# Feed-forward gate and up products by Strassen's scheme of halves, with down in a phase of its own

**Trace summary.** How to read it: one execution, slowest core, us unless ns; L and a number is a source line. 1 busy time by engine, 2 the same in 40 slices (tenths; PEclk the granted TensorE clock), 3 DMA queues, 4 the chain that set the end, 5 groups by cost and what they waited for, 6 DMA issues and landing times.

```text
span 3285.2 us, 38177 instructions
## 1 busy us (share of the span) xinstructions
PE 3034.4 (92%) x15147; PEld 2486.3 (76%) x15147; DVE 1635.2 (50%) x2124; ACT 1071.7 (33%) x1553; POOL 365.2 (11%) x365
## 2 busy tenths in 40 slices
PE   6889999999979879999999998999987999999996
PEld 5767777777757657888888876788766788888885
DVE  3555575674674453333333345555645455444545
ACT  3531542532532352111111124555743222112212
POOL 2210210200221200000000001333411000000000
PEclk8999999999989889999999999999988999999998
DMA  3222212212222542111111113333234211111112
GB/s 124 77 92 62 82 59 66 90 52 78 86 86 95 185 147 90 45 57 51 38 45 61 48 58 132 102 123 119 101 115 147 71 55 53 38 45 60 48 38 96
DMA packets 218919, 264.31 MB, mean 80 GB/s; under 512 B 11154, under 2 KB 175264, under 8 KB 218800
## 3 DMA queue, kind: packets, MB, share of 16 engines
q1 hardware_dynamic: 199472, 201.41, 19.2%
q0 software_dynamic: 13520, 44.48, 4.0%
q10 hardware_dynamic: 5808, 16.79, 1.8%
HBM read 201.77 MB, written 60.88 MB: 80 GB/s over the span
## 4 chain that ended last, share of the span: by engine, by line
PE 81%; DVE 9%; DMA 3%; ACT 3%; issue 2%; POOL 1%; SPq 0%; ACTq 0%; DVEq 0%
PE PS L321 28%; PE PS L606 19%; PE PS L344 19%; PE PS L1382 2%; PE PS L1348 1%; PE PS L1285 1%; PE PS L1274 1%; PE PS L2556 1%; DMA sb_branch<-u_scratch 1%; PE PS L1764 1%; PE PS L2543 1%; PE PS L1262 1%; PE PS L1441 1%; PE PS L1263 1%; DVE hL L404 1%
## 5 line engine op out<-in xcount | busy, mean ns | idle before, releaser
L606 PE MATMUL PS<-hH,w_H 128*128 128x512 f32 x1072 | 457.1, 426 | 40.0 <-DVE w_L L306 21.6
L606 PE MATMUL PS<-hH,w_L 128*128 128x512 f32 x1072 | 428.8, 400 | 0.0
L606 PE MATMUL PS<-hL,w_H 128*128 128x512 f32 x1072 | 427.5, 399 | 0.0
L321 PE MATMUL PS<-hH,w_H 128*128 128x512 f32 x1344 | 416.1, 391 | 8.9 <-DVE w_L L306 8.9
L321 PE MATMUL PS<-hL,w_H 128*128 128x512 f32 x1344 | 415.3, 390 | 0.0
L321 PE MATMUL PS<-hH,w_L 128*128 128x512 f32 x1344 | 414.8, 390 | 0.0
L306 DVE TENSOR_TENSOR w_L<-w_raw,w_H 128x1024 fp32r<-128x1024 f32 x192 | 239.5, 1249 | 315.5 <-ACT w_H L301 314.1
L1888 DVE TENSOR_TENSOR ffn_sum<-ffn_sum,PS 128x1024 f32<-128x1024 f32 x176 | 214.7, 1220 | 300.7 <-PE PS L344 300.7
L321 PEld LDWEIGHTS PS<-hH,w_H 128*128 128x128 f32 x1344 | 252.1, 188 | 63.6 <-issue 9.7
L321 PEld LDWEIGHTS PS<-hH,w_L 128*128 128x128 f32 x1344 | 253.1, 188 | 53.0
L321 PEld LDWEIGHTS PS<-hL,w_H 128*128 128x128 f32 x1344 | 253.1, 188 | 53.0
(11 more groups left out here) (395 smaller groups left out, 4548.8 us busy)
## 6 DMA issues: line engine op xcount, KB each, us to landing
w_raw<-in_w_in SPq DMA_DIRECT2D x63, 512.0 KB, 4.2
u_scratch<-unit_staged SPq DMA_DIRECT2D x50, 512.5 KB, 4.6
w_raw<-in_w_up SPq DMA_DIRECT2D x44, 512.0 KB, 3.7
w_raw<-in_w_ffn_gate SPq DMA_DIRECT2D x22, 512.0 KB, 3.7
w_raw<-in_w_ffn_up SPq DMA_DIRECT2D x22, 512.0 KB, 3.7
down_raw<-in_w_ffn_down SPq DMA_DIRECT2D x11, 1024.0 KB, 4.9
down_raw<-in_w_down SPq DMA_DIRECT2D x11, 1024.0 KB, 5.1
u_scratch<-unit_staged_f SPq DMA_DIRECT2D x21, 512.0 KB, 4.2
```

Source lines behind the costliest of these rows:

```text
L321: mm = e.matmul(PS[:, bank + half, :], w[:, k, :], x[:, k - x0, half * HALF:(half + 1) * HALF], start=(i == 0 and j == 0), stop=(i == len( ...
L606: mm = e.matmul(PS[:, f.bank(o, half), :], w[:, k0 + k, :], x[:, k, half * HALF:(half + 1) * HALF], start=(k == 0 and j == 0), stop=(k == ...
```

**Starting point.**

- time, median of 3 runs: 3283.92 us (3282.85 to 3288.38)
- profiled execution, its own time: 3286.91 us
- its span: 3285.2 us
- TensorE matmuls (PE): 3034.4 us busy, 92%, 15147 instructions
- TensorE weight loads (PEld): 2486.3 us, 76%
- VectorE (DVE): 1635.2 us, 50%
- ScalarE (ACT): 1071.7 us, 33%
- GpSimd (POOL): 365.2 us, 11%
- mean DMA traffic: 80 GB/s
- chain that ended last: PE 81%, DVE 9%, DMA 3%, ACT 3%

**Reference program.**

```python
# first block
h = rms_norm(x, norm_ffn_pre[l])
f = (jax.nn.silu(h @ w_ffn_gate[l]) * (h @ w_ffn_up[l])) @ w_ffn_down[l]
x = x + rms_norm(f, norm_ffn_post[l])
...
# second block: h = h + conv_ffn(rmsnorm(h, norm_ffn_g[layer]), ...)
def conv_ffn(x, w_up, conv_w, conv_b, w_down):
    h = x @ w_up
    h = lax.conv_general_dilated(
        h, conv_w[:, None, :], window_strides=(1,),
        padding=[(CONV_WIDTH - 1, 0)],
        dimension_numbers=('NWC', 'WIO', 'NWC'),
        feature_group_count=h.shape[-1]) + conv_b
    a, g = jnp.split(h, 2, axis=-1)
    return (jax.nn.silu(g) * a) @ w_down
```

**Modification.** Of the 22 tiles of 128 hidden features in each feed-forward, the first two are computed as before, and their down products come later. For the other 20 the pair of gate and up units is one product of a matrix of two by two blocks: the tokens' two halves of 512 against the two halves of 512 input features, with the weights' feature halves against gate and up. It is computed as seven products of 512 input features and 512 tokens (12 matmuls each) in place of eight. GpSimd forms the four sums of weights of each tile and, at the head of each feed-forward, the sums S1 to S4 of the tokens; ScalarE and VectorE split them into high and low parts. Three PSUM banks take the seven products. ScalarE copies one bank out twice, VectorE adds the rest in SBUF. The convolution now reads SBUF. Each finished tile of the 20 is stored to a scratch tensor in DRAM. After the last tile the down products run in 11 groups of two tiles with no other matmuls between, with two sets of operands, one in memory of its own and one in that of `hH`; the hidden tiles of groups 1 to 10 are loaded back.

```diff
+        UE_END = UE + 4
+        Q_SLOT = ((0, 0), (0, 1), (0, 2), (1, 0), (1, 1), (2, 0), (2, 1))
+        Q_BANK, Q_FIRST = (0, 1, 0, 1, 2, 1, 2), (0, 1, 4)
+        Q_T = (None, 2, None, 3, 1, 4, None)
+        quarter = lambda t, k0, half: t[:, k0:k0 + 4, half * HALF:(half + 1) * HALF]
...
+        A_SIDE = ((quarter(hH, 0, 0), quarter(hL, 0, 0)), (S2H, S2L), (quarter(hH, 4, 0), quarter(hL, 4, 0)),
+                  (S3H, S3L), (S1H, S1L), (quarter(hH, 4, 1), quarter(hL, 4, 1)), (S4H, S4L))
...
+        gq, uq = guE[:, 0, :], guE[:, 1, :]
...
+        def ffn_tiles(e, turn):
+            turn(None, True)
+            with e.Fori(1, NW - 1) as i:
+                turn(i, True)
+            turn(NW - 1, False)
...
         def sp_ffn(e, tag, prev, U0, w_first, c_first, w_second, c_second, w_down):
...
+            def turn(it, following):
+                if following:
+                    e.wait_ge(sem("fast_L"), own("fast_L", tag, 7, it, 7))
+                    e.sem_inc(s_held, 1)
+                    for i, (w, col) in enumerate(((w_first, c_first), (w_second, c_second))):
+                        e.dma_start(raw[(U0 + i) % 2][:, :, :], tile(w, col, 3, it)).then_inc(sem("fast_loaded"), 16)
+                if it is not None:
+                    if following:
+                        store(it, 0, 1)
+                    else:
+                        store(None, it, it + 1)
...
+                e.dma_start(guE[:, :, :], h_scr[:, 2 * i:2 * i + 2, :]).then_inc(sem("fast_loaded"), 16)
...
+        def pool_ffn(e, tag, prev, U0):
+            ffn_memory_free(e, prev)
+            added = sem("token_sums")
...
+            e.tensor_tensor(S1, q32(hH, 0, 1), q32(hH, 4, 1), ALU.add).then_inc(added, 1)
+            s(1)
+            e.tensor_tensor(S1, S1, q32(hL, 0, 1), ALU.add).then_inc(added, 1)
+            s(2)
+            e.tensor_tensor(S1, S1, q32(hL, 4, 1), ALU.add).then_inc(added, 1)
+            e.tensor_tensor(S3, q32(hH, 0, 0), q32(hL, 0, 0), ALU.add).then_inc(added, 1)
+            s(4)
+            e.tensor_tensor(S2, S1, S3, ALU.subtract).then_inc(added, 1)
+            rg, ru = raw[U0 % 2], raw[(U0 + 1) % 2]
+            def weight_sums(c, it):
+                e.wait_ge(sem("fast_loaded"), own("fast_loaded", tag, c * 32 + 32, it, 32))
+                done = lambda n: e.wait_ge(sem("fast_T"), own("fast_T", tag, 4 * c + n, it, 4))
+                e.tensor_tensor(t_of(1), ru[:, 0:4, :], rg[:, 0:4, :], ALU.subtract).then_inc(sem("fast_T"), 1)
+                done(1)
+                e.tensor_tensor(t_of(2), ru[:, 4:8, :], t_of(1), ALU.subtract).then_inc(sem("fast_T"), 1)
+                e.tensor_tensor(t_of(3), ru[:, 4:8, :], ru[:, 0:4, :], ALU.subtract).then_inc(sem("fast_T"), 1)
+                done(2)
+                e.tensor_tensor(t_of(4), rg[:, 4:8, :], t_of(2), ALU.subtract).then_inc(sem("fast_T"), 1)
+            e.wait_ge(sem("down_L"), since(tag, "down_L", 2))
+            weight_sums(0, None)
+            def turn(it, following):
+                if it is None:
+                    e.wait_ge(s_used, U0 + 4)
+                    e.wait_ge(sem("sums_L"), since(tag, "sums_L", 3))
+                    e.tensor_tensor(S4, q32(hH, 4, 0), f32(S2H), ALU.subtract).then_inc(added, 1)
+                    s(6)
+                    e.tensor_tensor(S4, S4, q32(hL, 4, 0), ALU.add).then_inc(added, 1)
+                    s(7)
+                    e.tensor_tensor(S4, S4, f32(S2L), ALU.subtract).then_inc(added, 1)
+                if following:
+                    weight_sums(1, it)
...
         def act_ffn(e, tag, prev, U0, conv):
...
+            def high(q, c, it):
+                if Q_T[q]:
+                    e.wait_ge(sem("fast_T"), own("fast_T", tag, 4 * c + Q_T[q], it, 4))
+                else:
+                    e.wait_ge(sem("fast_loaded"), own("fast_loaded", tag, 32 * c + 32, it, 32))
+                if c or it is not None:
+                    e.wait_ge(sem("fast_P"), own("fast_P", tag, 7 * (c - 1) + q + 1, it, 7))
+                e.activation(b_slot(q, U0, 0), b_source(q, U0), ACT.Copy).then_inc(sem("fast_H"), 1)
...
+            def up_start(c, it):
+                e.wait_ge(sem("fast_sum"), own("fast_sum", tag, 5 * c + 5, it, 5))
+                e.wait_ge(sem("fast_stored"), own("fast_stored", tag, 16 * c + 16, it, 16))
+                tile_conv(c, it, 1)
+            def tile_silu(c, it):
+                e.wait_ge(sem("conv_taps"), at(8 + 4 * c + 2, it, 4))
+                e.activation(siE[:, :], siE[:, :], ACT.Silu).then_inc(silu, 1)
+            def turn(it, following):
+                first = it is None
+                high(6, 0, it)
+                if conv and not first:
+                    up_start(-1, it)
+                e.wait_ge(sem("fast_P"), own("fast_P", tag, 1, it, 7))
+                if first:
+                    e.wait_ge(sem("hidden_H"), since(tag, "hidden_H", 2))
+                    e.wait_ge(sem("hidden_L"), since(tag, "hidden_L", 2))
+                elif conv:
+                    e.wait_ge(sem("conv_taps"), at(6, it, 4))
+                else:
+                    e.wait_ge(silu, own("silu", tag, 2, it, 1))
+                e.activation(gq[:, hi], PS[:, 0, :], ACT.Copy).then_inc(sem("fast_taken"), 1)
+                if conv and not first:
+                    tile_silu(-1, it)
+                if following:
+                    high(0, 1, it)
+                e.wait_ge(sem("fast_P"), own("fast_P", tag, 3, it, 7))
+                if not conv:
+                    if first:
+                        e.wait_ge(hid, since(tag, "hidden", 2))
+                    else:
+                        e.wait_ge(hid, own("hidden", tag, 2, it, 1))
+                    e.activation(siE[:, lo], PS[:, 0, :], ACT.Silu).then_inc(sem("fast_taken"), 1)
+                else:
+                    e.activation(gq[:, lo], PS[:, 0, :], ACT.Copy).then_inc(sem("fast_taken"), 1)
+                if following:
+                    for q in range(1, 5):
+                        high(q, 1, it)
+                e.wait_ge(sem("fast_sum"), own("fast_sum", tag, 4, it, 5))
+                if not conv:
+                    e.activation(siE[:, hi], gq[:, hi], ACT.Silu).then_inc(silu, 1)
+                else:
+                    e.wait_ge(sem("fast_taken"), own("fast_taken", tag, 2, it, 2))
+                    e.wait_ge(sem("conv_columns"), at(2, it, 1))
+                    if first:
+                        e.wait_ge(hid, since(tag, "hidden", 2))
+                    else:
+                        e.wait_ge(hid, own("hidden", tag, 2, it, 1))
+                    tile_conv(0, it, 0)
+                if following:
+                    high(5, 1, it)
+                if first:
+                    e.wait_ge(sem("token_sums"), since(tag, "token_sums", 8))
+                    sums_H(3, S4H, S4)
...
         def dve_ffn(e, tag, prev, U0, conv):
...
+            def tile_taps(c, it, u):
+                x, y = (uq, hfE) if u else (gq, siE)
+                o = 0 if u else 4
+                n = lambda k: at(4 + 2 * c + u + k, it, 2)
+                e.wait_ge(sem("conv_started"), n(1))
...
+            def tile_hidden(c, it):
+                e.wait_ge(silu, own("silu", tag, c + 1 + 2, it, 1))
+                if conv:
+                    e.wait_ge(sem("conv_taps"), at(8 + 4 * c + 4, it, 4))
+                else:
+                    e.wait_ge(sem("fast_stored"), own("fast_stored", tag, 16 * c + 16, it, 16))
+                    e.wait_ge(sem("fast_sum"), own("fast_sum", tag, 5 * c + 5, it, 5))
+                e.tensor_tensor(hfE[:, :], hfE[:, :] if conv else uq, siE[:, :], ALU.mult).then_inc(hid, 1)
+            def tile_sum(it, p, out, bank, other, before=None):
+                e.wait_ge(sem("fast_P"), own("fast_P", tag, p, it, 7))
+                if before is not None:
+                    e.wait_ge(sem("fast_sum"), own("fast_sum", tag, before, it, 5))
+                e.tensor_tensor(out, PS[:, bank, :], other, ALU.add).then_inc(sem("fast_sum"), 1)
+            def turn(it, following):
+                first = it is None
+                low(6, 0, it)
+                if conv:
+                    if not first:
+                        tile_taps(-1, it, 1)
+                        e.wait_ge(sem("conv_taps"), at(8, it, 4))
+                        e.wait_ge(sem("conv_started"), at(4, it, 2))
+                    c0 = C_CONV + 16
+                    e.tensor_copy(cvt[:, 0:8], cols[:, c0:c0 + 8] if first else cols[:, bass.ds(it * 8 + c0, 8)]
+                                  if following else cols[:, c0 + 8 * it:c0 + 8 * it + 8])\
+                        .then_inc(sem("conv_columns"), 1)
+                    e.wait_ge(sem("conv_columns"), at(2, it, 1))
+                elif not first:
+                    tile_hidden(-1, it)
+                    e.wait_ge(hid, own("hidden", tag, 2, it, 1))
+                e.wait_ge(sem("fast_taken"), own("fast_taken", tag, 1, it, 2))
```

(175 more changed lines are left out.)

282 lines of the change are left out of this document (155 added, 127 removed).

**Estimate beforehand.** The prediction took TensorE's matmuls to bound both feed-forward loops. It summed 3283.9 - 108.6 (removed matmuls) + 17 (convolution chain) + 24 (heads) + 4 (down) = 3220 us, range 3190 to 3262.

**After the run.** Run time stayed within half a per cent, down by 0.46%.

The changed kernel takes 3271.45 us (median of 6 runs, 3269.10 to 3279.64) against 3287.97 us for the kernel before in the same comparison (6 runs, 3282.85 to 3298.05): a ratio of 0.9954, 95% interval 0.9935 to 0.9973. It is faster by 0.5%, or 16.5 us, where 64 us were forecast, and it lies above the forecast range of 3190 to 3262 us.

What follows compares the result with a forecast made beforehand.

Steps and rivals of the forecast that it cites:

- the head: Head of each feed-forward: GpSimd's token sums partly covered by matmuls; about 12 us charged per feed-forward, 24 us in all.
- What the change removes: Both feed-forward loops: twenty tiles each lose 480 matmuls in total at 226 ns, 108.6 us, all on the path.
- The seventh operand: Head of each feed-forward: three more GpSimd token additions, 17 us, come before the seventh product.
- The convolving loop: Convolving feed-forward: VectorE's about 14.8 us a tile fits beneath 19.0 us of matmuls; a chain still adds some 17 us.
- a chain: Convolving tile, sixth product through convolution and taps to bank 1's freeing: 0.7 to 1.0 us longer than the seven products.
- The phase of down: Down products after the tiles: with loads under way early, the phase is charged 4 us.
- The rival: All 40 tiles: GpSimd and VectorE slow one another, over 2.7 us more each; 3331 us at 3.2; chance of slower 0.06.

**Why the prediction was wrong.**

The direction was right, the size was not: 3220 us (3190 to 3262) was forecast, 3271.45 us measured. In the profiled executions 99 us of the 108.6 us of removed matmuls came back, where 45 us were forecast. The main cause is the head of each feed-forward, the time until the first tile of seven products is done: in the two feed-forwards it took 67.8 us more than the same matmuls at the kernel before's pace, where 24 us were charged.

- **What the change removes.** The forecast took 480 matmuls of 226 ns off the path, 108.6 us. They are gone (15147 matmuls became 14667), and both loops are still bound by TensorE or within 1.35 us of it per tile. This step holds, but the price of those that stay was put at no more than before: in the seven products a matmul costs 231.4 ns on the mean, a tile 19.44 us in place of 19.0, also in the plain feed-forward where TensorE is busy throughout. That is 16.7 us over the 38 tiles behind the two first ones. It stayed with the weight sums nearly left out, with the taps nearly left out, and with both. Its cause is open.
- **The head was mis-sized, and this is the main miss.** The forecast charged 12 us to each feed-forward; 31.5 and 36.3 us were measured. It counted GpSimd's additions for the sums of the tokens (28.5 us for five, 25.9 us measured) and let VectorE work beside them at its own speed: it took the 0.69 us of a split that reads PSUM for splits that read SBUF twice. GpSimd and a VectorE instruction whose operands are both in SBUF exclude each other for whole instructions, so a split of 0.68 us took 5.07 us, two of 2.28 us took 6.6 us each, and TensorE stood idle 17.4 us and came back at half clock. With four of the eight additions in each head nearly left out the kernel took 3247.3 us, 24 us less. With the last three of them only moved behind those splits, the splits were fast again, the wait fell by 12.8 us, and the kernel took 3269.5 us: the collision went elsewhere. So the token sums are what makes the head long, and the work that GpSimd was to take off the others was in good part paid for by VectorE on the path. How the 24 us divide between the exclusion and GpSimd's own time isn't shown, since leaving an addition out takes away both.
- **The seventh operand.** The seventh product of the first tile needs the fourth token sum. The forecast knew that it comes last and put its lateness on GpSimd. GpSimd had it ready 24 us before ScalarE split it; the split stood at the end of the tile's queue. With the two split instructions moved forward the wait fell from 8 to about 1 us and the kernel took 3262.4 us, 9 us less.
- **The convolving loop.** The forecast added VectorE's work to about 14.8 us a tile (the terms that it names make 14.6), found that it fits, and named a chain (sum, convolution start, taps, last sum, second start, eviction, taps) to which it gave 0.7 to 1.0 us a tile, 17 us. The waits, most of them ahead of the third and the fourth product, cost 1.35 us a tile. The chain is real: with the taps nearly left out the tile fell to 19.44 us. But 0.9 us of it needs GpSimd's weight sums too: with them nearly left out a split fell from 1502 to 705 ns, ScalarE no longer waited for a sum, and the tile took 19.90 us.
- **The phase of down.** It was charged 4 us. New waits of 5.5 and 3.6 us stand in its first group: in the first feed-forward VectorE stands waiting for the second group's operands, whose load ScalarE waits for, before it takes the next block out of PSUM; in the second it is still at the last tile's taps. But waits of 4.0 and 8.0 us ahead of the last down group of the kernel before are gone, so down and the end gained 8 us.
- **The rival.** By the forecast's own way to end slower, GpSimd and VectorE slow one another; it placed that in every tile, at over 2.7 us. The mechanism was right; it acts most in the head, where the additions are four times as long.

The Trainium skill, page "SBUF — State Buffer", section "SBUF: two separate sides", gives the rule of exclusion for a VectorE instruction with two SBUF inputs. The trace agrees, with 5.07 us beside GpSimd and 0.68 us without, and 0.69 us for sums that read PSUM even beside GpSimd.

**What to carry to other kernels.**

Work given to GpSimd is not free beside VectorE: count the instructions of VectorE that read two SBUF operands in the same stretch, and add GpSimd's time to theirs, as if one engine did both. Moving three additions away from one collision bought 2 us here, as both engines stayed on the way to the same tile; halving the additions bought 24 us. VectorE's sums that read one operand from PSUM weren't slowed, but no run here turned a slowed instruction into one of these. When a product needs an operand made once, look where its last step stands in each queue, not only when its first engine is done.

**What the runs showed of the hardware that was not expected.**

- Two engines in turn, whole instruction by whole instruction: 5.07 us for a split of 512 columns beside GpSimd, 0.68 us alone; GpSimd's 2048 columns 4.6 us alone and up to 6.4 us beside VectorE.
- Matmuls of one shape, one clock (1.00) and no idle time start 226.5 ns apart in the kernel before's loop and 231.4 ns apart in the tiles of seven products. Four of the seven products run at 233 ns, two at 230 ns and the last at 226.6 ns. The cause isn't known, but three candidates fall away. In the phase of down 442 matmuls start in 100 us, though its blocks too are 12 matmuls with a wait for VectorE ahead of each, at more DMA traffic and with VectorE busier than in the tiles (85 GB/s and 53% there). With GpSimd's weight sums nearly left out the 434 stayed. What differs in the program is that all twelve matmuls of a product write one PSUM bank, where down and the loop of the kernel before take two in turn; this wasn't tried, and the last product, at 226.6 ns, writes one bank too.

```profile
1780.00:1880.00 100.00, 100.00 (x442) 82.23 (x441) 64.73 (x55) 20.09 (x20) 0.00 (x0) 1.00 0.28 95
```

- The granted clock of the first head in finer stretches: 0.50 behind the wait ahead of the first product, 1.00 from 1296 us, and 0.50 again in the idle stretch of 17.4 us. Matmuls then started 0.43 us apart for 3.4 us, until it rose to 1.00.

```profile
1289.50:1296.00 6.50, 4.51 (x11) 3.54 (x12) 6.50 (x4) 2.25 (x3) 6.50 (x3) 0.50 0.00 0
1296.50:1303.00 6.50, 2.93 (x13) 2.06 (x11) 6.50 (x2) 0.00 (x0) 6.34 (x3) 1.00 0.00 0
1303.50:1316.50 13.00, 0.00 (x0) 0.00 (x0) 11.88 (x8) 2.65 (x4) 5.50 (x1) 0.50 0.00 0
1316.60:1320.00 3.40, 3.31 (x8) 2.67 (x9) 1.03 (x2) 0.00 (x0) 0.00 (x0) 0.50 0.43 127
1320.50:1330.00 9.50, 8.99 (x40) 7.04 (x38) 5.31 (x6) 3.42 (x6) 5.90 (x4) 1.00 0.19 47
```
